# Two of the second scale's halves and half a gate of a decoder block's modulation computed at other places

### What does this kernel compute?

```python
mod = silu(c) @ w_ada + b_ada                      # c: (1, 2048), w_ada: (2048, 6 * 2048), float32
shift1, scale1, gate1, shift2, scale2, gate2 = split(mod, 6)
h = rms_norm(x, norm1_g) * (1 + scale1) + shift1   # x: (512, 2048)
proj = h @ w_in                                    # keys, values, queries, gates of two attentions
mix = concat([fox_attention(...), nsa_attention(...)]) @ w_out
x = x + gate1 * mix
h = rms_norm(x, norm2_g) * (1 + scale2) + shift2
x = x + gate2 * (square(relu(h @ w_up)) @ w_down)  # w_up: (2048, 8192)
```

### What was edited?

VectorE now does only halves 0 to 3 in the projection. The second scale moves to the attention: half 4 by TensorE, in the place of half 6, and half 5 by VectorE, one piece in each of the items 5 to 20 of the attention's loop. Half 6, of the second gate, is done by TensorE in blocks 2 to 9 of the up projection, one group of 2 pieces in each block, and is broadcast in block 11; its bias comes by a DMA of its own. The stream's order follows. The rope's tables and work tiles move into the memory of w_lo, the partial sums get memory of their own, and two of the 23 slots (late places 12 and 13) come free later, after half 5 is summed.

```diff
@@ stream order @@
-PE_HALVES = 1
-PE_FIRST = PER * (ADA - PE_HALVES)
+FRONT_HALVES, PE_HALF, DVE_HALF = 4, (4, 6), 5
+def half_first(h):
+    return PER * (ADA1 + h)
+def group_pieces(g):
+    return [half_first(PE_HALF[g // 8]) + 2 * (g % 8) + e for e in range(2)]
+GROUP_OF = {a: g for g in range(16) for a in group_pieces(g)}
...
+VECTOR_AT = {item: item - 5 for item in range(5, 5 + PER)}
+GATE_BLOCKS = range(2, 10)
+GATE_GROUP = {UNIT_UP + 8 * j + 5: 8 + i for i, j in enumerate(GATE_BLOCKS)}
...
-    left = [("ada", a) for a in range(PER * ADA1, PE_FIRST)]
+    left = [("ada", a) for a in range(PER * ADA1, half_first(FRONT_HALVES))]
...
-    wanted += [(GROUP_AT[(a - PE_FIRST) // 2], 1, ("ada", a)) for a in range(PE_FIRST, PER * ADA)]
-    return out + [piece for _, _, piece in sorted(wanted)] + [("w", n) for n in range(UNIT_OUT + HL, UNIT_END)]
+    wanted += [(GROUP_AT[g], 1, ("ada", a)) for g in range(8) for a in group_pieces(g)]
+    wanted += [(item, 1, ("ada", half_first(DVE_HALF) + x)) for item, x in VECTOR_AT.items()]
+    out += [piece for _, _, piece in sorted(wanted)]
+    for n in range(UNIT_OUT + HL, UNIT_END):
+        out += [("w", n)] + [("ada", a) for a in (group_pieces(GATE_GROUP[n]) if n in GATE_GROUP else ())]
+    return out
@@ slots that come free in the attention @@
-             13: (LATE[14], LATE[12], LATE[13]), 14: (LATE[7],), 16: KRAW_SLOTS}
+             13: (LATE[14],), 21: (LATE[12], LATE[13]), 14: (LATE[7],), 16: KRAW_SLOTS}
@@ phase_attention @@
-        ra, rb = sb(chunk(12), "rope_a", [P, 512]), sb(chunk(12, 2048), "rope_b", [P, 512])
-        tabs = sb(chunk(13), "tabs", [P, B_SEE - B_COS])
+        s.part = sb(TAIL_AT + 2432, "ada_parts_late", [P, 4 * KT])
+        tabs = nc.alloc_sbuf_tensor_at("tabs", [P, B_SEE - B_COS], F32, offset=s.w_lo_at)[:, :]
+        ra, rb = (nc.alloc_sbuf_tensor_at(f"rope{i}", [P, 512], F32, offset=s.w_lo_at + 4 * PIECE + 2048 * i)[:, :] for i in range(2))
...
-            ... LATE[12]: ((roped, 6),), LATE[13]: ((roped, 6),),
+            ... LATE[12]: ((s.late_set, 5),), LATE[13]: ((s.late_set, 5),),
...
                 if i in SPLITS_AT:
+                    dve.wait_ge(roped, 6)
                     split_lo(nc, dve, s, UNIT_OUT + SPLITS_AT[i])
+                if i in VECTOR_AT:
+                    accumulate(nc, dve, s, half_first(DVE_HALF) + VECTOR_AT[i])
+                if i == 5 + PER:
+                    late_half(nc, dve, s, DVE_HALF)
@@ phase_out @@
                 row_unit(nc, pe, s, UNIT_UP + u, [s.gb[0]], columns_of(h_hi, h_lo), 2 * u, u == 0, u == 7)
-                if u >= 6:
-                    broadcast_gate(NB + u - 6)
...
                 stream(UNIT_UP + u)
-                if u < 6:
-                    gate_diag(NB + u - 4)
@@ phase_mlp, SyncE @@
+            sp.dma_start(s.gate2_bc, A.gate2_bias[0, :].partition_broadcast(P)).then_inc(s.x_in, 16)
@@ phase_mlp, TensorE, block j of the up projection @@
+                    if UNIT_UP + 8 * j + u in GATE_GROUP:
+                        column_group(nc, pe, s, GATE_GROUP[UNIT_UP + 8 * j + u])
+                if j == PICK_BLOCK:
+                    pe.wait_ge(s.columns_kept, 2)
+                    for c in range(2):
+                        nc.tensor.matmul(s.gb[2 + c][:, :], s.base[:, C_PICK + c:C_PICK + c + 1].broadcast_to([P, P]), s.ada_rows,
+                                         start=True, stop=True).then_inc(s.bc_done, 1)
@@ phase_mlp, ScalarE @@
+                if j == GATE_BLOCKS[-1]:
+                    act.wait_ge(s.columns_used, 16)
+                    nc.scalar.activation(s.ada_rows, s.mb[3][:, :], ACT.Copy).then_inc(s.columns_kept, 1)
@@ phase_mlp, VectorE @@
+                if j == PICK_BLOCK:
+                    dve.wait_ge(s.x_in, 48)
+                    for c in range(2):
+                        v = s.gate2_bc[:, c * 512:(c + 1) * 512]
+                        dve.wait_ge(s.bc_done, 4 + c + 1)
+                        nc.vector.tensor_tensor(v, v, s.gb[2 + c][:, :], ALU.add).then_inc(s.mod_read, 1)
```

More of the change, by code:

```diff
@@ L103, with vector_count @@
 PER = KT
-PE_HALVES = 1
-PE_FIRST = PER * (ADA - PE_HALVES)
+FRONT_HALVES, PE_HALF, DVE_HALF = 4, (4, 6), 5
[4 more added lines that the diff above has]
+GROUP_OF = {a: g for g in range(16) for a in group_pieces(g)}
+def vector_count(a):
+    return a + 1 if a < half_first(FRONT_HALVES) else half_first(FRONT_HALVES) + a - half_first(DVE_HALF) + 1
 GROUPS = ((0, 1), (1, 2), (2, 3), (3, 4), (4, 6), (6, 8), (8, 10), (10, 12), (12, 14), (14, 16))
@@ L191, in spent_at @@
     if kind == "ada":
-        return GROUP_AT[(x - PE_FIRST) // 2] if x >= PE_FIRST else i / len(STREAM) - 1
+        g = GROUP_OF.get(x)
+        if g is None:
+            return x - half_first(DVE_HALF) + 5 if x >= half_first(DVE_HALF) else i / len(STREAM) - 1
+        if g < 8:
+            return GROUP_AT[g]
+        kind, x = STREAM[i - group_pieces(g).index(x) - 1]
     if kind == "cmp":
@@ L327, in lay_out @@
         late = own_first(ada[:, :, 2:6], e, 3).reshape(KT, P, 8, HALF)[:, :, 0:7].transpose(2, 0, 1, 3).reshape(7 * KT, P, PIECE)
-        late = np.concatenate([turned(late[KT * h:KT * h + KT].reshape(D, HALF)).reshape(KT, P, PIECE) for h in range(7 - PE_HALVES)]
-                              + [late[(7 - PE_HALVES) * KT:]], 0)
+        late = np.concatenate([turned(late[KT * h:KT * h + KT].reshape(D, HALF)).reshape(KT, P, PIECE) if h not in PE_HALF
+                               else late[KT * h:KT * h + KT] for h in range(7)], 0)
         rows1 = np.concatenate([b_ada[0:2].reshape(32, P), own_first(b_ada[2:6], e, 1).reshape(64, P),
@@ L336, in lay_out @@
                                     w["cmp_pe_v"][0], forget], 0), P - KT - 6 - 2 * CMP_LEN - 1)
-        per_half.append({"weights": weights, "cmp": np.concatenate(cmp_units, 0), "ada": np.concatenate([ada1, late], 0),
+        per_half.append({"gate2_bias": own_first(b_ada[5:6], e, 1)[:, 0:HALF], "weights": weights, "cmp": np.concatenate(cmp_units, 0), "ada": np.concatenate([ada1, late], 0),
                          "rows": np.stack([rows1, rows2], 1)})
@@ L365, in load_pieces @@
                 sp.wait_ge(s.cmp_used, y + 1)
-            elif before == "ada" and y >= PE_FIRST:
-                sp.wait_ge(s.columns_used, (y - PE_FIRST) // 2 + 1)
+            elif before == "w":
+                sp.wait_ge(s.w_lo_ready, y + 1)
+            elif y in GROUP_OF:
+                sp.wait_ge(s.columns_used, GROUP_OF[y] + 1)
             else:
-                sp.wait_ge(s.w_lo_ready if before == "w" else s.ada_used, y + 1)
+                sp.wait_ge(s.ada_used, vector_count(y))
         if i >= GROW and SLOT[i] >= R and (BEFORE[i] is None or BEFORE[i] < GROW):
@@ L411, in late_half, with add_bias @@
     v = s.part[:, first % (4 * KT):first % (4 * KT) + PER].rearrange("p (t e) -> p e t", e=2)
-    dve.wait_ge(s.ada_used, first + PER)
+    dve.wait_ge(s.ada_used, vector_count(first + PER - 1))
     nc.vector.tensor_tensor(v[:, 0, :], v[:, 0, :], v[:, 1, :], ALU.add).then_inc(s.late_summed, 1)
-    dve.wait_ge(s.late_summed, h + 1)
+    dve.wait_ge(s.late_summed, min(h, FRONT_HALVES) + 1)
     nc.vector.tensor_tensor(s.late[:, q, 8 * half:8 * half + 8], v[:, 0, :], s.cols[:, 0, b:b + 8], ALU.add).then_inc(s.late_set, 1)
[L418 to L425, removed]
+def add_bias(nc, dve, s):
+    q, half = divmod(PE_HALF[0], 2)
+    b = (2 + q) * KT + 8 * half
+    shape = lambda v: v.rearrange("p (c t) -> p c t", c=2)
+    nc.vector.tensor_tensor(shape(s.late[:, q, 8 * half:8 * half + 8]), s.ada_sums.rearrange("p (t c) -> p c t", c=2),
+                            shape(s.cols[:, 0, b:b + 8]), ALU.add).then_inc(s.mod_read, 1)
 def vector_stream(nc, dve, s, first, last):
@@ L433, in vector_stream @@
             split_lo(nc, dve, s, x)
-        elif kind == "ada" and x < PE_FIRST:
+        elif kind == "ada" and x < half_first(FRONT_HALVES):
             accumulate(nc, dve, s, x)
@@ L440, in column_group @@
 def column_group(nc, pe, s, g):
[L442 to L446, removed]
+    q = g % 8
+    if q == 0 and g:
+        pe.wait_ge(s.columns_kept, 1)
+    for e, a in enumerate(group_pieces(g)):
         i = PLACE["ada", a]
@@ L1005, in _ @@
             normalise(B_Q + 1, 0, 4)
-            dve.wait_ge(s.late_set, 7 - PE_HALVES)
+            dve.wait_ge(s.late_set, FRONT_HALVES)
             dve.wait_ge(scaled, 4)
@@ L1084, in _ @@
             sp.dma_start(w2[:, :, :, :], A.w2).then_inc(w2_in, 16)
-            sp.dma_start(tabs[:, :], A.tabs[:, B_COS:B_SEE]).then_inc(tabs_in, 16)
+            sp.dma_start(tabs, A.tabs[:, B_COS:B_SEE]).then_inc(tabs_in, 16)
             sp.dma_start(seen[:, :], A.tabs[:, B_SEE:B_END]).then_inc(see_in, 16)
@@ L1092, in _ @@
             guards |= {LATE[c]: ((s.cmp_used, 16),) for c in range(8, 12)}
-            guards |= {LATE[6]: ((s_done, FOX),), LATE[7]: ((turned, CS + 1),), LATE[12]: ((roped, 6),), LATE[13]: ((roped, 6),),
```

(29 more changed lines are left out.)

### What does the profiler show before the change?

How to read it: one execution, slowest core, us unless ns; L and a number is a source line. 1 busy time by engine, 2 the same in 40 slices (tenths; PEclk the granted TensorE clock), 3 DMA queues, 4 the chain that set the end, 5 groups by cost and what they waited for, 6 DMA issues and landing times. The chain is left out here.

```text
span 920.1 us, 10966 instructions; the slowest of 8 cores (905.4 to 920.1 us)
## 1 busy us (share of the span) xinstructions
PE 862.3 (94%) x3962; PEld 665.4 (72%) x3962; DVE 741.2 (81%) x1031; ACT 477.5 (52%) x715; POOL 66.3 (7%) x59
## 2 busy tenths in 40 slices
PE   5899899999999989999889999998999999999997
PEld 3677688878778778777656667666777777777775
DVE  5988887889887887888773655888888988888887
ACT  6233333134334323343333555677777777777774
POOL 0000000000000000000183000010111111110000
PEclk9778788889999999999999999999999999999999
DMA  8989999899799999999749998996999999899991
GB/s 269 333 261 332 292 319 290 271 328 321 244 299 324 329 326 321 332 324 317 238 173 290 334 320 298 288 335 219 290 332 322 297 332 306 290 316 336 324 338 58
DMA packets 75317, 272.96 MB, mean 297 GB/s; under 512 B 8406, under 2 KB 9177, under 8 KB 74752
## 3 DMA queue, kind: packets, MB, share of 16 engines
q1 hardware_dynamic: 75168, 272.15, 91.2%
q0 software_dynamic: 96, 0.12, 0.0%
HBM read 271.59 MB, written 0.52 MB: 296 GB/s over the span
## 5 line engine op out<-in xcount | busy, mean ns | idle before, releaser
L386 ACT ACTIVATE w_hi<-w_raw 128x1024 fp32r<-128x1024 f32 x144 | 152.4, 1060 | 205.8 <-DMA w_raw<-in_weights 167.6
L392 DVE TENSOR_TENSOR w_lo<-w_raw,w_hi 128x1024 fp32r<-128x1024 f32 x144 | 177.8, 1240 | 63.9 <-ACT w_hi L386 61.4
L479 PE MATMUL product_bank<-w_hi,act_hi 128*128 128x512 f32 x384 | 160.4, 418 | 20.3 <-DVE w_lo L392 9.2
L402 DVE CUSTOM_DVE_ANT_0 w_raw<-w_raw,c_spread 128x1024 f32<-128x1024 f32 x145 | 172.6, 1217 | 6.2 <-DMA w_raw<-in_ada 6.1
L392 DVE TENSOR_TENSOR w_lo<-keys_values,w_hi 128x1024 fp32r<-128x1024 f32 x120 | 153.3, 1286 | 25.4 <-ACT w_hi L386 22.2
L480 PE MATMUL product_bank<-w_lo,act_hi 128*128 128x512 f32 x384 | 158.2, 412 | 0.0
L481 PE MATMUL product_bank<-w_hi,act_lo 128*128 128x512 f32 x384 | 157.8, 411 | 0.0
L386 ACT ACTIVATE w_hi<-keys_values 128x1024 fp32r<-128x1024 f32 x120 | 127.4, 1061 | 41.4 <-PE product_bank L481 40.4
L479 PE MATMUL product_bank<-w_hi,o_hi 128*128 128x512 f32 x320 | 134.3, 420 | 7.2 <-DVE w_lo L392 2.1
L481 PE MATMUL product_bank<-w_hi,o_lo 128*128 128x512 f32 x320 | 125.5, 392 | 0.0
L480 PE MATMUL product_bank<-w_lo,o_hi 128*128 128x512 f32 x320 | 125.2, 391 | 0.0
(11 more groups left out here) (253 smaller groups left out, 1084.5 us busy)
## 6 DMA issues: line engine op xcount, KB each, us to landing
w_raw<-in_ada SPq DMA_DIRECT2D x153, 512.0 KB, 7.5
w_raw<-in_weights SPq DMA_DIRECT2D x144, 512.0 KB, 7.5
keys_values<-in_weights SPq DMA_DIRECT2D x120, 512.0 KB, 7.8
late_place<-in_weights SPq DMA_DIRECT2D x45, 512.0 KB, 8.0
w_raw<-in_cmp SPq DMA_DIRECT2D x16, 512.0 KB, 5.8
front_work<-in_ada SPq DMA_DIRECT2D x9, 512.0 KB, 9.0
keys_values<-in_ada SPq DMA_DIRECT2D x7, 512.0 KB, 9.7
keys_values<-in_x SPq DMA_DIRECT2D x3, 1024.0 KB, 10.9
```

Of the source, the lines that this page charges most:

```text
L386: nc.scalar.activation(s.w_hi[:, n % HL], s.slots[SLOT[i]], ACT.Copy).then_inc(s.w_hi_ready, 1)
L392: nc.vector.tensor_tensor(s.w_lo[:, n % HL], s.slots[SLOT[i]], s.w_hi[:, n % HL].bitcast(F32), ALU.subtract).then_inc(s.w_lo_ready, 1)
L402: nc.vector.tensor_tensor_reduce(s.slots[SLOT[i]], s.slots[SLOT[i]], s.c_bc[:, (a % 2) * PIECE:(a % 2 + 1) * PIECE], 1.0, 0.0, ALU.mult, A ...
L479: nc.tensor.matmul(out, a_hi, b_hi, start=start, stop=False)
```

### How fast was the old version?

| | us |
|---|---|
| median of 3 runs | 916.71 (915.77 to 921.47) |
| profiled execution | 921.86 |
| its span (slowest core, 5) | 920.1 |
| the other cores' spans | 905.4 to 915.9 |
| busy TensorE / VectorE / ScalarE / GpSimd | 862.3 / 741.2 / 477.5 / 66.3 |
| DMA | 272.96 MB, mean 297 GB/s |

### What did the forecast say?

The prediction took the DMA to set the projection's pace, with TensorE the limit after the change. It summed 25 us saved and 15 us given back to 10 us faster: 907 us, range 893 to 921.

### Faster or slower?

The kernel now needs 1.5% more time.

The changed kernel took 934.8 us in the median of 4 runs (927.67 to 938.11), the kernel before on the same chip 916.24 us (913.5 to 921.47). The ratio is 1.0146, 95% interval 1.0083 to 1.021: slower, where 907 us had been forecast. On a second chip the medians were 923.2 and 915.58 us, ratio 1.0108 (0.9997 to 1.0218). The ratios, and the counts of cores further down, leave out runs in which one die was disturbed as a whole.

The account below looks back on a forecast made before the run.

Parts of the forecast that it names:

- Step 1: Projection: with 32 pieces (51 us of DMA) taken out, TensorE becomes the limit, so 22 to 27 us are saved, not 51.
- Step 2: Attention and up projection: 16 pieces each go mostly into DMA slack, costing 10 to 15 us, TensorE's 8 us of groups included.
- Step 3: Attention: VectorE's 16 pieces, 20 us of work, should mostly fit beside the matmuls and cost 3 to 5 us.
- Step 4: Last 40 us of the kernel: the stream has ended, DMA share is 0.51, and this slack can take moved bytes.

### Why was the prediction wrong?

The forecast was 907 us, 10 us faster, with a range of 893 to 921 us. The changed kernel took 934.8 us on the first chip (ratio 1.0146) and 923.2 us on another (ratio 1.0108).

**The main cause.** What the projection won was lost again behind it, in two stages whose costs add. On cores of full clock (a mean granted clock near 0.98, so no stretch near 0.8) the projection became 19 us shorter on core 6, the one compared, and 22 us in the mean; the attention became 11 to 12 us longer and the up projection 9 us. So nothing is left of the 10 us: cores of full clock took 909.6 us against 907.1 before, on the same chip. The moved bytes filled the DMA time that had been free (the share on core 6 from 600 to 640 us went from 0.79 to 1.00, in the last 40 us from 0.52 to 0.71), but in the attention (a share of 1.00 from 480 to 540 us) and in the up projection (0.97 from 640 to 720 us) hardly any was free, and there the work of VectorE and TensorE on them came on top. Windows of core 6 (clock, DMA share and GB/s at the end of the line), before:

```profile
600.00:640.00 40.00, 34.95 (x151) 25.61 (x150) 32.61 (x42) 29.17 (x43) 3.04 (x2) 1.00 0.79 258
865.00:905.00 40.00, 35.22 (x152) 27.19 (x150) 32.09 (x28) 24.56 (x24) 0.00 (x0) 0.99 0.52 175
```

After:

```profile
600.00:640.00 40.00, 36.62 (x157) 28.32 (x158) 33.44 (x39) 29.59 (x39) 3.31 (x2) 0.96 1.00 318
868.00:908.00 40.00, 34.65 (x150) 26.75 (x148) 31.77 (x28) 24.38 (x23) 0.00 (x0) 0.97 0.71 235
```

The rest of the 18.6 us between the medians of the first chip is low clock. The time is that of the slowest core, and in 7 of 8 runs of the changed kernel that one had a stretch at a granted clock of about 0.81. A core with one took 921.0 us in the changed kernel and 912.1 to 913.5 us before, so a stretch costs 11 us in place of 5 to 6, and a second one cost 9 us more. Inside such a stretch TensorE is the limit of the projection in both kernels, and the change wins nothing there. Windows of core 5, before and after:

```profile
120.00:160.00 40.00, 40.00 (x154) 33.32 (x153) 33.52 (x56) 12.14 (x15) 0.00 (x0) 0.81 0.97 305
```

```profile
120.00:160.00 40.00, 40.00 (x154) 33.25 (x153) 33.61 (x55) 12.13 (x15) 0.00 (x0) 0.81 0.98 306
```

TensorE is busy all 40 us and does 154 matmuls in both. At full clock, core 6 did 169 before and 174 after in this window. Outside the stretch such a core does gain: in the first profiles the cores with one ended the projection at 437.2 us after and 455.7 us before, 18.5 us sooner, against 22 us for the cores of full clock.

**Step 1, TensorE becomes the limit of the projection and 22 to 27 us come back: right in kind, a little large.** In the projection ScalarE's waits turned from landings (83.7 us) to TensorE (85.1 us). But TensorE's pace became 709 matmuls in 160 us, 177 in 40 us, not the 186 taken from one window. The gain was 18.9 us on core 6, 22 to 23 us between the means of the full-clock cores, and 18.5 us on cores of low clock.

**Step 2, the DMA's bytes and TensorE's groups cost 10 to 15 us together, since they hide each other: this is the step that failed.** They do hide each other, but only within a stage. The bytes and the VectorE work of the second scale's second half hit the attention (11 us, all gone when that half was put back in the projection, which also frees two slots earlier: 106.1 us against 117.2). The groups and the bytes of the gate's half hit the up projection (9 us). These are two stages one behind the other, and the costs add: 20 us. Inside a stage the costs do hide each other. With the gate's column matmuls cut to 32 of 512 columns, the up projection fell by 6 us and the down projection rose by 3 to 8 us with waits for weights; with the bytes cut to an eighth too, the down projection was back at 95.7 us, the up projection at 204.3, and cores of full clock were 6 us faster.

**Step 3, VectorE's 16 pieces fit beside the matmuls for 3 to 5 us: wrong.** With VectorE's instructions cut to 64 of 1024 columns the attention fell by only 1.4 us, with the bytes cut to an eighth by only 3.4 us, with that half back in the projection by 11 us. The VectorE instruction stands in program order between one item's maximum and the next one's, so the next item waits for its landing and then for 1.2 us of work; the weights that stand behind the pieces in the stream are late as well (one split waited 3.7 us). With this term the losses were put at 13 to 20 us, of which the sum took 15; on core 6 they were 21.

**Step 4, the reserve of the last 40 us takes up what is left: right.** The down projection took 95.7 us in both kernels, while its last 40 us went from a DMA share of 0.52 to 0.71.

**What the prediction did not have: the clock.** The row at a granted clock of 0.76 to 0.81 in the projection stood in the profile of before, and was passed over. The Trainium skill (TensorE: Matmul & The Clock Gate, Part 1) says that a peak-current limiter takes a die to 13/16 of the clock once three of its cores run dense matmuls; 13/16 is 0.81, which the trace agrees with. It says that the whole die goes together; here cores 4 and 5 stood at 0.81 from 640 to 760 us while cores 6 and 7 of the same die had 1.00, so here it went by pairs, and the measurement decides. What sets a stretch off no run here shows.

**What stays open.** On the first chip 6 of 16 cores had a second stretch (10 of 32 in all four runs). On the next chip none of 24 had. In the kernel before it was 4 of 136 on one chip and none of 56 on another. These are different chips, so whether the change brings the second stretch was not settled. One count speaks, weakly, against the stalls of the attention as its cause: with VectorE's work made short the attention was still 10 us longer than before, and none of 80 cores had a second stretch, on the chip where the kernel before had 4 of 136. In the single run with the half's bytes cut, on the same chip, 2 of 8 had a second one.

### What carries over to other kernels?

Bytes can be moved for nothing only into DMA time that is free in the new place: look at the DMA share of each stage at which they are to land, and add the costs of different stages, while within one stage the largest wall counts. When one cost in a stage is taken away and nothing happens, take away the second as well before it is called harmless. And before a stage is called limited by the DMA, look at its windows on the cores of low clock: inside such a stretch the change won nothing here, and in 7 of 8 runs of the changed kernel a core with one set the time.

### What did the runs show of the hardware?

In the profiles of all chips but the third a granted clock of 0.81 came in stretches, by pairs of cores (0 and 1, 2 and 3, and so on), the same in both of the pair. In the first profile after, core 4 had one to 200 us and one from 640 to 800 us:

```profile
680.00:720.00 40.00, 40.00 (x166) 29.77 (x165) 28.95 (x26) 25.85 (x28) 4.60 (x3) 0.81 1.00 330
720.00:760.00 40.00, 40.00 (x168) 29.70 (x167) 29.44 (x25) 25.63 (x27) 3.37 (x3) 0.81 1.00 330
```

Core 6 in the same windows:

```profile
680.00:720.00 40.00, 39.08 (x183) 28.01 (x181) 32.58 (x28) 28.30 (x31) 4.79 (x3) 1.00 1.00 331
720.00:760.00 40.00, 39.27 (x179) 28.67 (x178) 32.66 (x29) 29.31 (x33) 4.89 (x3) 1.00 1.00 330
```

That is 8% fewer matmuls. How often it comes depended on the chip far more than on the kernel: of the kernel before 6 of 56 cores had a stretch on one chip and 92 of 136 on another, and there the kernel with the second scale's second half put back in the projection had 54 of 72.
